# Four of eight embedding projections placed behind the expert blocks in a two-layer hybrid trunk

## The diff under test

The first four tiles (`EARLY_P`) are projected in routing as before, two of them ahead of the ranks and two behind the owners. The other four move behind the expert blocks. Their rows of `p` are loaded into `cin1`, scratch of the routing, once routing has finished with it; they are transposed and projected behind the last block, the last tile within the first steps of the loop over the tiles. The square now writes over the projection in PSUM in place of `junk`, and comes after the copy. The third weight slot and TensorE's entry into the experts wait for four tiles in place of eight, while the fetches of stored projections (but the first) wait for all stores. The rsqrt of the norm is split in two.

```diff
@@ -109,6 +109,7 @@
     PAIRS = TILES // 2
     EARLY = 6
     TAIL0 = 3
+    EARLY_P = TILES // 2
     assert (TILES, KD, D, F, NE, HC * P) == (8, 8, 1024, 256, 32, 512)
     assert SEQ * TOPK <= (HALF + 1) * NE and SEQ <= 8 * P
 
@@ -217,9 +218,12 @@
         gate_t, e_buf = at(C, 8192, D), at(C, 9216, D)
         e_got = [at(C, 10240 + 1024 * u, D) for u in range(2)]
 
-        p_all = at(C, 6144, TILES, PLE)
+        p_all = at(C, 6144, EARLY_P, PLE)
         e_out = [at(C, 10240 + 1024 * u, D) for u in range(2)]
-        pT = at(C, 8192, PAIRS, 2, 2, P)
+        pT = at(C, 8192, EARLY_P // 2, 2, 2, P)
+        p_late = at(cin1, 0, TILES - EARLY_P, PLE)
+        pT_late = at(C, 8192, PAIRS - EARLY_P // 2, 2, 2, P)
+        e_late = [at(C, 9216, D), at(C, 11264, D)]
         slot = [C[:, 0:6144], A[:, 0:6144], C[:, 6144:12288]]
         w_gu = [s[:, 0:KD * 2 * F].rearrange("p (a k f) -> p a k f", a=2, k=KD) for s in slot]
         w_dn = [s[:, KD * 2 * F:6144].rearrange("p (k f) -> p k f", k=2) for s in slot]
@@ -302,7 +306,7 @@
         x_gathered = [sem(f"x_gathered{u}") for u in range(3)]
         y_stored = [sem(f"y_stored{u}") for u in range(2)]
         y_fetched = [sem(f"y_fetched{u}") for u in range(2)]
-        p_loaded = sem("p_loaded")
+        p_loaded, p_late_loaded = sem("p_loaded"), sem("p_late_loaded")
         e_stored = [sem(f"e_stored{u}") for u in range(2)]
         e_fetched = [sem(f"e_fetched{u}") for u in range(2)]
         out_stored = sem("out_stored")
@@ -601,7 +605,7 @@
                             load_head(2 * i + (2 + u), u, part)
                 sp.wait_ge(*S_pe.before(HEADS * l + HEADS))
                 settle(sp, passed)
-                sp.dma_start(p_all, I["p"][l, 0].rearrange("(t p) d -> p t d", p=P)).then_inc(p_loaded, 16)
+                sp.dma_start(p_all, I["p"][l, 0, 0:EARLY_P * P].rearrange("(t p) d -> p t d", p=P)).then_inc(p_loaded, 16)
 
                 def load_p():
 
@@ -646,11 +650,14 @@
                     if b == 2:
 
                         for u in range(2):
-                            sp.wait_ge(e_stored[u], 16 * PAIRS * l + 16 * PAIRS + 16)
+                            sp.wait_ge(e_stored[u], 16 * PAIRS * l + 8 * EARLY_P + 16)
                         settle(sp, passed)
                     load_dn(load_gu(b, b), b)
                 prev, n, half = counters(sp, l, passed, halves=True)
                 pairs = sp.value_load(cells[0:1, POS + 6:POS + 7], min_val=0, max_val=MAXB // 2)
+                sp.wait_ge(*K_vec.after(l, "rows_half"))
+                settle(sp, passed)
+                sp.dma_start(p_late, I["p"][l, 0, EARLY_P * P:SEQ].rearrange("(t p) d -> p t d", p=P)).then_inc(p_late_loaded, 16)
 
                 def weights(b, here, nxt, last, small, i):
                     def go():
@@ -676,6 +683,8 @@
 
                 def fetch_e(t, u, i):
                     sp.wait_ge(*E_vec.after(TILES * l + t - 2, "e_scaled"))
+                    if not (isinstance(t, int) and t == 0):
+                        sp.wait_ge(e_stored[u], 16 * PAIRS * l + 16 * PAIRS + 16)
                     settle(sp, passed)
                     sp.dma_start(e_got[u], rows_of(e_dram, t)).then_inc(e_fetched[u], 16)
 
@@ -824,8 +833,8 @@
                         bounds_check=SEQ - 1, oob_is_err=False).then_inc(x_gathered[s], 16)
 
 
-                gp.wait_ge(*P_act.before(TILES * l + TILES))
-                rsqrt(m_e[:, 2, :], m_e[:, 1, :], m_e[:, 0, :], TILES, 4 * EPS, E_pool, l, "eps", "rstd")
+                gp.wait_ge(*P_act.before(TILES * l + EARLY_P))
+                rsqrt(m_e[:, 2, 0:EARLY_P], m_e[:, 1, 0:EARLY_P], m_e[:, 0, 0:EARLY_P], EARLY_P, 4 * EPS, E_pool, l, "eps", "rstd")
 
                 gp.wait_ge(*K_vec.after(l, "rows_half"))
                 settle(gp, passed)
@@ -858,7 +867,15 @@
                     guarded(gp, b <= n, store)
 
                 block_loop(gp, n, rows)
-                lag_loop(gp, [(2, norm(2))])
+
+                def norm_x(t, u, i):
+                    norm(2)(t, u, i)
+                    if isinstance(t, int) and t == 1:
+                        gp.wait_ge(*P_act.before(TILES * l + TILES))
+                        rsqrt(m_e[:, 2, EARLY_P:TILES], m_e[:, 1, EARLY_P:TILES], m_e[:, 0, EARLY_P:TILES], TILES - EARLY_P, 4 * EPS,
+                              E_pool, l, "eps_late", "rstd_late")
+
+                lag_loop(gp, [(2, norm_x)])
 
 
         @block.scalar
@@ -1070,7 +1087,7 @@
 
                 def p_turned(t, u, i):
                     if isinstance(t, int) and t == TILES - 1:
-                        for k in range(PAIRS):
+                        for k in range(EARLY_P // 2):
                             act.wait_ge(*PT_pe.after(l, f"pair{k}"))
                             nc.scalar.copy(pT[:, k].rearrange("p a b c -> p (a b c)"), bank(k % 2)).then_inc(*PT_act.next(f"pair{k}"))
 
@@ -1078,27 +1095,25 @@
                 act.wait_ge(*K_vec.after(l, "g_diff"))
                 nc.scalar.activation(rs(1, TILES, NG), rs(0, TILES, NG), ACT.Exp).then_inc(*K_act.next("g_exp"))
 
-                def project(i):
-
-                    for u in range(2):
-                        g = TILES * l + (2 * i + u)
-                        act.wait_ge(*P_pe.after(g))
-                        act.wait_ge(*P_act.after(g - 1, "squared"))
-
-                        nc.scalar.activation(junk[:, :], banks(2 + 2 * u), ACT.Square, scale=2 * float(D) ** -0.5,
-                                             accum_out=m_e[:, 0, 2 * i + u:2 * i + u + 1]).then_inc(*P_act.next("squared"))
-                        act.wait_ge(e_stored[u], 16 * PAIRS * l + 16 * i + 16)
-                        nc.scalar.copy(e_out[u], banks(2 + 2 * u)).then_inc(*P_act.next("copied"))
-                        act.wait_ge(*P_act.after(g, "copied"))
-                        settle(act, passed)
-                        act.dma_start(rows_of(e_dram, 2 * i + u), e_out[u]).then_inc(e_stored[u], 16)
+                def embedded(t):
+                    g, u = TILES * l + t, t % 2
+                    b, dst = (2 + 2 * u, e_out[u]) if t < EARLY_P else (6 - 2 * u, e_late[u])
+                    act.wait_ge(*P_pe.after(g))
+                    act.wait_ge(e_stored[u], 16 * PAIRS * l + 16 * (t // 2) + 16)
+                    nc.scalar.copy(dst, banks(b)).then_inc(*P_act.next("copied"))
+                    act.wait_ge(*P_act.after(g, "copied"))
+                    nc.scalar.activation(banks(b), banks(b), ACT.Square, scale=2 * float(D) ** -0.5,
+                                         accum_out=m_e[:, 0, t:t + 1]).then_inc(*P_act.next("squared"))
+                    settle(act, passed)
+                    act.dma_start(rows_of(e_dram, t), dst).then_inc(e_stored[u], 16)
 
                 act.wait_ge(*FX.square.before(24 * l + 2 * TILES))
-                project(0)
+                embedded(0)
+                embedded(1)
                 act.wait_ge(*K_vec.after(l, "e_diff"))
                 nc.scalar.activation(rs(9, 2, TILES)[:, 1], rs(9, 2, TILES)[:, 0], ACT.Exp).then_inc(*K_act.next("e_exp"))
-                for i in range(1, PAIRS):
-                    project(i)
+                for t in range(2, EARLY_P):
+                    embedded(t)
 
 
                 prev, n, half = counters(act, l, passed, halves=True)
@@ -1141,7 +1156,22 @@
                     guarded(act, b < n, lambda: h_evac(m, not small))
 
                 block_loop(act, n, expert)
-
+                for k in range(EARLY_P // 2, PAIRS):
+                    act.wait_ge(*PT_pe.after(l, f"pair{k}"))
+                    nc.scalar.copy(pT_late[:, k - EARLY_P // 2].rearrange("p a b c -> p (a b c)"), bank(k % 2)
+                                   ).then_inc(*PT_act.next(f"pair{k}"))
+                embedded(EARLY_P)
+                embedded(EARLY_P + 1)
+
+                def norm_x(t, u, i):
+                    norm(2)(t, u, i)
+                    if isinstance(t, int) and t == 0:
+                        embedded(EARLY_P + 2)
+
+                def turn_x(t, u, i):
+                    turn(2)(t, u, i)
+                    if isinstance(t, int) and t == 0:
+                        embedded(EARLY_P + 3)
 
                 def ple_main(t, u, i):
                     g = TILES * l + t
@@ -1151,7 +1181,7 @@
                     act.wait_ge(*E_pe.after(g, "g_hi"))
                     nc.scalar.activation(gate_t[:, 512:1024], bank(3), ACT.Tanh, scale=0.5).then_inc(*E_act.next("t_hi"))
 
-                lag_loop(act, [(2, norm(2)), (1, turn(2)), (0, ple_main)])
+                lag_loop(act, [(2, norm_x), (1, turn_x), (0, ple_main)])
 
 
         @block.vector
@@ -1687,6 +1717,7 @@
                 def ple_main(t, u, i):
                     g = TILES * l + t
                     v.wait_ge(*E_pool.after(l))
+                    v.wait_ge(e_stored[0], 16 * PAIRS * l + 16 * PAIRS + 16)
                     v.wait_ge(e_fetched[u], 16 * (PAIRS * l + i) + 16)
                     v.wait_ge(h_final, g + TILES)
```

(59 more changed lines are left out.)

## What the kernel has to compute

```python
m = rmsnorm(h, ffn_norm_g[i])
h = h + hier_moe(m, router_group_w[i], router_group_b[i], router_expert_w[i],
                 router_expert_b[i], moe_w_gate[i], moe_w_up[i], moe_w_down[i])

gate = jax.nn.sigmoid(rmsnorm(h, ple_norm_g[i]) @ ple_gate_w[i])
e = rmsnorm(p[i] @ ple_proj_w[i], ple_post_norm_g[i])    # p[i]: 1024 x 256, ple_proj_w[i]: 256 x 1024
h = h + gate * e
...
# an expert block of up to 128 tokens
xb = t[tok_b]
hb = jax.nn.silu(xb @ w_gate[e]) * (xb @ w_up[e])
return (hb @ w_down[e]) * w_b[:, None]
```

## The kernel as it stood

| what | us |
|---|---|
| median of three runs | 2206.82 |
| the profiled execution, time | 2210.36 |
| the profiled execution, span of the trace | 2208.6 |
| TensorE busy in the span | 1998.1 |
| VectorE busy | 1009.5 |
| ScalarE busy | 638.1 |
| GpSimd busy | 371.1 |

### Profiler output for the unedited kernel

How to read it: one execution, slowest core, us unless ns; L and a number is a source line. 1 busy time by engine, 2 the same in 40 slices (tenths; PEclk the granted TensorE clock), 3 DMA queues, 4 the chain that set the end, 5 groups by cost and what they waited for, 6 DMA issues and landing times.

```text
span 2208.6 us, 34711 instructions
## 1 busy us (share of the span) xinstructions
PE 1998.1 (90%) x9032; PEld 1108.9 (50%) x9032; DVE 1009.5 (46%) x2247; ACT 638.1 (29%) x1521; POOL 371.1 (17%) x538
## 2 busy tenths in 40 slices
PE   4999899999979999969979998999999799999698
PEld 2555466655535545534435554666555354454244
DVE  2479856655341111125425897666543321111353
ACT  2333255632131111111133332656221211111121
POOL 1332200021012222210013321000210122221100
PEclk9999899999989999989989998999999899999799
DMA  7011141010289999955310112411003799999422
GB/s 247 15 29 28 39 157 44 16 39 29 104 312 369 392 381 376 387 222 187 106 29 15 29 28 52 157 32 34 20 29 146 295 374 382 377 376 372 144 91 95
DMA packets 122174, 361.98 MB, mean 164 GB/s; under 512 B 18805, under 2 KB 53957, under 8 KB 105172
## 3 DMA queue, kind: packets, MB, share of 16 engines
q1 hardware_dynamic: 104980, 318.74, 39.7%
q0 software_dynamic: 14784, 33.59, 4.1%
q10 hardware_dynamic: 2304, 8.39, 1.0%
HBM read 319.50 MB, written 59.51 MB: 172 GB/s over the span
## 4 chain that ended last, share of the span: by engine, by line
PE 75%; DMA 13%; issue 4%; DVE 3%; ACT 3%; SPq 1%; DVEq 0%; POOL 0%; ACTq 0%; POOLq 0%
PE ps L1767 30%; PE ps L2128 7%; DMA region_c<-in_moe_w_up_dram 7%; PE ps L1930 5%; PE ps L2124 4%; PE ps L1788 4%; PE ps L1962 3%; PE ps L2149 3%; PE ps L1942 3%; DMA region_a<-in_moe_w_up_dram 2%; PE ps L1736 2%; PE ps L2143 2%; PE ps L1862 2%; PE ps L2109 2%; PE ps L2049 2%
## 5 line engine op out<-in xcount | busy, mean ns | idle before, releaser
L1767 PE MATMUL ps<-region_b,region_c 128*128 128x512 f32 x1024 | 453.0, 598 | 12.9 <-DVE region_c L1236 12.9
L1767 PEld LDWEIGHTS ps<-region_b,region_c 128*128 128x128 f32 x1024 | 193.5, 192 | 239.5 <-issue 239.0
L1767 PE MATMUL ps<-region_a,region_c 128*128 128x512 f32 x512 | 226.0, 596 | 0.0
L1647 DVE SCALAR_TENSOR_TENSOR region_a<-region_a,ps 128x128 f32<-128x128 f32 x66 | 23.4, 354 | 386.2 <-ACT region_a L1114 386.2
L2128 PE MATMUL ps<-region_c,region_a 128*128 128x512 f32 x336 | 148.8, 596 | 13.8 <-DMA region_c<-in_moe_w_up_dram 13.7
L1767 PEld LDWEIGHTS ps<-region_a,region_c 128*128 128x128 f32 x512 | 97.3, 192 | 118.8 <-issue 118.8
L1930 PE MATMUL ps<-region_c 96*128 96x512 f32 (+3 forms) x384 | 147.3, 493 | 0.0
L1427 DVE TENSOR_REDUCE neg_max<-ps 128x1 f32<-128x128 f32 (+7 forms) x128 | 97.0, 758 | 109.9 <-PE ps L1933 109.1
L1114 ACT ACTIVATE region_a<-ps 128x128 f32<-128x128 f32 x66 | 21.8, 330 | 363.9 <-PE ps L2128 243.0
L1736 PE MATMUL ps<-ident,region_c 128*128 128x128 f32 x496 | 68.2, 285 | 61.6 <-DVE region_c L1220 58.7
L1942 PE MATMUL ps<-ident,region_a 128*128 128x128 f32 x576 | 91.3, 286 | 25.1 <-ACT region_a L1044 25.0
(11 more groups left out here) (348 smaller groups left out, 3088.9 us busy)
## 6 DMA issues: line engine op xcount, KB each, us to landing
region_c<-in_moe_w_gate_dram SPq DMA_DIRECT2D x44, 1024.0 KB
region_c<-in_moe_w_up_dram SPq DMA_DIRECT2D x44, 1024.0 KB
region_c<-in_moe_w_down_dram SPq DMA_DIRECT2D x44, 1024.0 KB
region_a<-in_moe_w_gate_dram SPq DMA_DIRECT2D x22, 1024.0 KB
region_a<-in_moe_w_up_dram SPq DMA_DIRECT2D x22, 1024.0 KB
region_a<-in_moe_w_down_dram SPq DMA_DIRECT2D x22, 1024.0 KB
region_c<-choice_outputs SPq DMA_DIRECT2D x32, 512.0 KB, 4.4
qk_heads<-gains SPq DMA_DIRECT2D x32, 384.0 KB, 4.1
```

Source lines behind the costliest of these rows:

```text
L1767: ins = mm(dst, lhsT[:, k, :], w[:, k, a:b], start=(k == 0), stop=(k == KD - 1))
```

## A guess before measuring

The weight stream was taken as the limit inside the experts. Entry and stream together gave 8 us per layer and the tail 1, so 2 x 9 = 18 us off 2206.8: 2189 us, range 2178 to 2201 us.

## On the chip

The edit hardly moved the run time (-0.28%).

| | us |
|---|---|
| before, median of 9 runs beside it | 2206.82 (2202.56 to 2209.28) |
| changed, median of 9 runs | 2199.34 (2198.91 to 2203.78) |
| ratio, changed to before | 0.9972, 95% interval 0.9963 to 0.9981 |
| changed, span of the profiled execution (before 2208.6) | 2197.4 |

The kernel is 7.5 us faster (0.28%, interval 0.19 to 0.37%). The two traces are 11.2 us apart, since the profiled execution of before, at 2210.36 us, was slower than each of those nine runs.

A forecast was written before the change was run, and what follows sets the result against it.

The forecast's parts named there:

- The entry: Start of the experts: gathers issued at 634.75 us let TensorE's first turn come at about 643.5, some 8 us earlier.
- The stream: Expert weights inside the experts: the weight stream is the limit and gains 7.8 us, taken with the entry as 8 per layer.
- a closed hole: Weight stream from 648 to 658 us, DMA engines busy only 0.63: the 3.7 us hole closes.
- 1.6 MB fewer bytes: Weight stream: four stores of 0.5 MB less one late load of 0.5 MB, 4.1 us at 388 GB/s.
- The tail: Behind the experts: a kept clock outweighs store collisions and ScalarE's extra copies, 1 us gained per layer.
- the late products: Behind the experts: 16 transposes and four projections fit into TensorE's idle times of 16.44 and 5.06 us, adding little.
- The 6.9 us: First gate product behind the experts: a kept clock would shorten its 10.13 us, for what takes 6.9 us later.
- extra copies ahead of the norms: ScalarE behind the experts: its added copies count against the kept clock's gain, with no size of their own.
- The way to a slower kernel: Behind the experts: half clock, late projections double, ScalarE loses 10 us per layer, stream gives 6: 2215 us; slower 0.04.

The follow-up runs named there:

- run 34: Not a follow-up run or kernel: the sentence says that the two layers run 34 and 32 expert blocks, so no change or time belongs to it.

## Afterwards

### Why the prediction held in direction and missed in size

The forecast was 18 us off, 2189 us: 8 us per layer from TensorE's earlier entry into the experts and from the weight stream, and 1 us per layer from the tail, the stretch between the last expert product and the second tile's turn. Measured were 7.5 us off, 2199.34 us.

**The entry was right.** It was said that the gathers, issued at 634.75 us, would set TensorE's entry into the experts some 8 us earlier. They were issued at 634.82 and took 8.07 us (the forecast had put in 8.79, the time of a store, which happened to be near); the entry came at 643.03 in place of 651.60, and measured from the end of the mixer it moved by 8.05 and 7.25 us in the two layers.

**The stream was the right limit, but its gain was mis-sized: this is the first step that failed.** The forecast took 8 us per layer, from a closed hole of 3.7 us (a stretch in which the DMA engines stood idle, as the third of three weight slots waited for stores) and 1.6 MB fewer bytes for 4.1 us. Measured from the end of the mixer to the end of the experts, both layers together gained 13.0 us against one profile of the kernel before and 7.2 against another, 10.1 in the mean, in place of 16. The forecast rested on one trace of before, whose execution (2210.36 us) was 3.5 us over the median. Both parts of the mechanism are shown; their sizes are known less well. With the third weight slot held until the hole was back, and the entry kept early, the kernel took 2207.02 us, and the hole cost 5.6 us of entry and experts in two layers, where 7.4 had been counted for it. With four stores of 0.5 MB per layer put back into the stream, without a hole and with the early entry, it took 2207.76 us and lost 8.2 us there; for the 1.6 MB that the change takes away net, that is 6.2 us by the same rate (an estimate), where 8.2 had been counted. So each of them alone takes back more than half of the head's gain and, with the tail's loss, the whole of the kernel's; by the medians of the whole kernel the two cost 7.7 and 8.4 us. Whether they overlap the runs do not settle. The 8 us per layer were there at first and shrank inside the experts: from the end of the mixer, the gate weights of the sixth block were issued after 82.1 us in place of 89.8 in the first layer and 80.4 in place of 89.2 in the second, those of the last block 5.9 and 6.0 us earlier (3.7 and 3.2 against the second profile of before). What wears the gain down there is not shown. TensorE's early entry is worth little by itself: with the stores back and the entry still early, 1.9 us of the 10.1 are left, less than the 5.8 us by which the two profiles of before differ.

**The tail was given the wrong sign: this is the second step that failed.** It was forecast to give 1 us per layer, since the late products would fit into TensorE's idle time and keep its clock up. That half was right in the changed kernel: they fit (eight transposes per layer, not the 16 forecast, and four projections), the first gate product of the first layer took 7.13 us in place of 10.13, that of the second 7.13 in place of 9.03, and with all late work left out the kernel took 2195.12 us, against 2192.43 with TensorE's late work kept, a difference that is not clear of noise. The 6.9 us set beside the 10.13 as what the product takes later is not in the rows that were cited for it, but the trace bears it out (7.03 us at a granted clock of 1.00). What was counted too low is ScalarE, whose extra copies ahead of the norms had been named and given no size. Its copies and squares of the late tiles stand in its program ahead of the norm of the first tile, which started 2.4 us late in the first layer and 5.5 us late in the second, where ScalarE had itself waited 4.35 us for TensorE's first late projection. With ScalarE's part of the late tiles left out the kernel took 2192.43 us; with it, and only its order changed, 2199.31. So 6.9 us are lost to it. The tails of the two layers came out 3.1 us longer together in place of 2 us shorter. The way to a slower kernel that the forecast had named, late projections at half clock in front of the norms and 10 us lost per layer, came only in part: the granted clock of the stretch with the late work was 0.91 and 0.84, not a half.

**Main cause of the outcome:** the weight stream, relieved of a hole and of stores, ends the experts some 10 us earlier in two layers, and the tail behind them takes about 3 us back, as ScalarE's late work costs 6.9 us (2199.31 us against 2192.43 without it) and TensorE's kept clock returns only part of it.

Of the clock, the Trainium skill says on its page "TensorE: Matmul & The Clock Gate", section "What's actually happening", that the engine runs at 1.2 GHz when it has been idle and at 2.4 GHz when busy. The trace agrees: in the kernel with all late work left out, with nothing between the last expert product and the first turn, the granted clock from there up to the second tile's turn was 0.63 in the mean; in the changed kernel, with transposes and projections there, it was 1.00. It is not so in every trace: with ScalarE's late work left out and TensorE's kept, it was 0.89 in the first layer and 1.00 in the second.

What stays open: the runs do not say why the two profiles of before differ by 5.8 us in entry and experts, nor why TensorE needs 3.10 us in one layer and 5.63 in the other between its last expert product and its late work. The two layers run 34 and 32 expert blocks, so that the loop over the blocks ends in another way is a guess, not tried. The price of ScalarE's work was measured as a whole: how much of it are the copies and squares, how much the wait for the buffer of an earlier store (2.78 us in the second layer), and how much TensorE's late start, no run separates.

### What to carry to other kernels

In a stage fed by a saturated weight stream, count bytes and holes: an engine that enters earlier without them gains next to nothing (1.9 us of 10.1 here). When work moves into another engine's idle time, look at each engine that handles it: TensorE had 16 us idle there and the work cost it nothing net; ScalarE had idle time too, but the first step of the next stage, the norm, stood behind the moved work in its program and started 2.4 and 5.5 us late. And a gain of a few us is not read from one pair of traces when one stage of the kernel before differs by 5.8 us between its own two profiles.

### What was not expected of the hardware

Work in a stretch in which TensorE had been idle did not lengthen the tails but shortened them by 3.0 us in two layers (63.4 against 66.4 us, one trace each): eight transposes and four projections per layer cost nothing net, and the mean granted clock of the whole execution was 0.966 to 0.969 with them and 0.956 to 0.962 without.

The stream moved 407 GB/s from 648 to 658 us in the changed kernel. The Trainium skill, page "DMA: Bandwidth & Descriptors", section "Where 436 GB/s comes from", gives 435 GB/s as the ceiling of the fabric and about 358 GB/s as the limit of a core's share of HBM (a stack's 716 over two cores), the one that is to bind between HBM and SBUF. Here, where one core ran alone, the stream was above the second and below the first: 376 GB/s from 750 to 800 us, 382 from 640 to 950. The measurement decides, and a cost in bytes is best taken from the trace's own rate.

A byte in this stage may cost less than that rate says, which is not shown: the 2.1 MB of stores put back per layer are 5.4 us at 388 GB/s, 10.8 in two layers (an estimate), and the medians differ by 8.4 us, but each of them is known only to some 2 us.
